# Reordering the RMSNorm, pooling, projection and diff-attention steps of a two-layer decoder trunk

## The chip, the cores and the metric

The kernel runs on the 8 cores of one Trainium2 chip, one sequence of the batch on each core, with no exchange between them. The metric is the device time of the slowest core, in microseconds. Each core has TensorE (PE: matrix products and transposes, which write to PSUM), VectorE (DVE), ScalarE (ACT), GpSimd (POOL) and SyncE (SP). Transfers are issued from the queues of SP and POOL.

## The reference, cut to what matters

Each core computes two layers over x of 2048 tokens by 1024 channels:

```python
h = rms_norm(x, attn_norm_g[l]); proj = h @ w_in[l]      # 6664 columns
# A: causal pooling, windows 2/4/8/16 over 4 groups of 128 channels
outs.append((c - lag) / cnt - u32[:, :, g])              # c = cumsum, lag = c shifted by the window
y_pool = einsum('bsgc,gcd->bsgd', stack(outs), pool_w) * pool_scale
# B: differential attention, 4 heads; QK-norm, rotary on 16 of 64 dims
a = softmax(s1) - lam * softmax(s2)                      # causal
o_diff = rms_norm(a @ v, diff_subln_g) * (1 - lam_init)
# C: forgetting attention, 8 heads; QK-norm, logits + F_t - F_s
x = x + (sum of sigmoid(gates) * branch @ w_branch) @ w_out[l]
x = x + hierarchical_moe(rms_norm(x, ffn_norm_g[l]), ...)          # 16 experts, all computed
x = x + sigmoid(rms_norm(x, ple_norm_g[l]) @ w_ple_gate[l]) * (p[l] @ w_ple[l])
```

So each layer has three RMSNorms over the 1024 channels. `rms_norm` is y = v * rsqrt(mean(v²) + 1e-6) * g.

## The kernel before, in words

The residual stream stays in SBUF as `x_sb`, 16 tiles of 128 tokens. Every operation is recorded by `A(engine, function, r=reads, w=writes)` in a graph. Each engine takes its own operations in the order in which the program records them, and the graph adds a semaphore wait for each read or write of a named buffer that another operation still uses. No planner moves anything, so the order of the recording is the order of each engine's queue. A `fence` is a tiny VectorE memset which claims old and new names of a buffer that is reused.

**RMSNorm** (`rmsnorm_to_hT`, lines 327 to 349, called three times in each layer) makes `hT`, the normed input with channels on the partitions. It has two passes over the 16 tiles. In the first, ScalarE squares a tile into one of the two `TB` buffers (L333) and VectorE sums it into one column of `sn` (L334). After the last tile, one Sqrt over all 16 columns (L335, with a load of ScalarE's function table) and one reciprocal (L337) follow. In the second pass VectorE scales a tile by its column and by the gain `g_bc` into `TB[t % 2]` (L342), TensorE transposes it in eight blocks into PSUM bank t % 2 (L345), and ScalarE copies the bank to `hT` (L347). `g_bc` lies in `TF0` and `TF1`.

**Pooling** (L424 to L466) takes 16 items, 4 channel groups by 4 blocks of 512 tokens. For an item TensorE projects 512 tokens with 8 products into bank 4 or 5 (L440), GpSimd puts the 16 columns of halo in front (L443, L445), ScalarE copies the bank to `U[0]` (L446), GpSimd saves the next halo (L447), VectorE doubles the window in g + 1 sums (L452) and subtracts (L459 or L462) into `DB`, TensorE multiplies `DB` by the group's matrix into bank 6 (L464), and ScalarE scales that into `yT` (L465). There is one `U[0]` and one `DB`.

**Attention** runs in 8 units, 4 of differential and 4 of forgetting attention ("fox"). A unit first makes Q, K and V for 2048 tokens in four groups `tg` of four tiles: `emit_M` (projections into banks of half `tg % 2`: L508 for Q and K, L511 for V), `emit_CH` (QK-norm: Square L537, sum L538, Ln L539, Exp L540, product L541, gain L545 or L548; for diff units a cast L550 and the rotary L556 to L561), and `emit_T` (eight transposes L567, the copy of QK L569, the copy of V L576 or L573 and L574). The recorded order is:

```python
emit_M(0); emit_CH(0)
for tg in range(1, 4):
    emit_M(tg); emit_T(tg - 1); emit_CH(tg)
emit_T(3)
```

Then the scores are taken in steps (q, kb), block of 512 queries by block of 128 keys: `emit_S` (two products), `emit_E` (two Exps, L611 or L620), `emit_AV` (L635 and L637, or L643), with the scores of the next step issued one step ahead. When a block of queries is done, `emit_post_a` is recorded behind the next step's Exps and `emit_post_b` two steps later. In a diff unit the banks O1, O2 (4, 5) hold the sums of values and L1, L2 (6, 7) the sums of weights. The inverse of L is taken as Exp(-Ln L) (L649 to L652), O1 and O2 are multiplied by it (L653, L654), and post_b subtracts with lambda (L670), squares (L671), sums over the channels on TensorE (L672), takes Ln and Exp (L673, L674) and scales into `yT` (L675).

The gates, the branch products, the output product and the experts follow. The change doesn't touch them. The functions that it touches:

Of the kernel before, what the change touches and what calls it, by code (L numbers as in the profile page):

```python
# [159 lines left out]
def build_program(NL, layer0):  # L160
# [35 lines left out]
    with es:  # L196
# [130 lines left out]
        def rmsnorm_to_hT(g_dram_row):  # L327
            fence(["TF0", "TF1"], ["g_bc"])
            G.dma("sp", g_bc, g_dram_row.partition_broadcast(128), w=["g_bc"], slot="g_bc")
            for t in range(NT):  # L330
                tb = TB[t % 2]
                kt = ("TB", t % 2)
                A("act", lambda e, t=t, tb=tb: e.activation(tb[:], x_sb[:, t, :], AF.Square), r=[("x", t)], w=[kt])  # L333
                A("dve", lambda e, t=t, tb=tb: e.tensor_reduce(sn[:, t:t + 1], tb[:], AX.X, ALU.add), r=[kt], w=[("sn", t)])  # L334
            A("act", lambda e: e.activation(sn[:, 16:32], sn[:, 0:16], AF.Sqrt, bias=eps_t[:], scale=1.0 / D),  # L335
              r=[("sn", t) for t in range(NT)] + ["eps_t"], w=["sn1"])
            A("dve", lambda e: e.reciprocal(sn[:, 32:48], sn[:, 16:32]), r=["sn1"], w=["sn2"])  # L337
            for t in range(NT):
# [28 lines left out]
        for li in range(NL):  # L367
# [67 lines left out]
            for g in range(4):  # L435
                wwin = 2 ** (g + 1)
                for q in range(NQ):
                    bank = 4 + (g * NQ + q) % 2
                    for k in range(8):
                        A("pe", lambda e, g=g, q=q, k=k, bank=bank, wv=wv: e.matmul(pb[bank], wv[:, k, g * 128:(g + 1) * 128], hT[:, k, qsl(q)], start=(k == 0), stop=(k == 7)),  # L440
                          r=[wk] + hT_all[4 * q:4 * q + 4], w=[("pb", bank)])
                    if q == 0:
                        A("pool", lambda e: e.memset(U[0][:, 0:16], 0.0), w=["U0"])  # L443
                    else:
                        A("pool", lambda e: e.tensor_copy(U[0][:, 0:16], halo[:]), r=["halo"], w=["U0"])  # L445
                    A("act", lambda e, bank=bank: e.copy(U[0][:, 16:528], pb[bank]), r=[("pb", bank)], w=["U0"])  # L446
                    A("pool", lambda e: e.tensor_copy(halo[:], U[0][:, 512:528]), r=["U0"], w=["halo"])  # L447
                    src, srck = U[0], "U0"
                    sh = 1
                    for step in range(g + 1):  # L450
                        dst, dstk = (U[1], "U1") if step % 2 == 0 else (U[2], "U2")
                        A("dve", lambda e, src=src, dst=dst, sh=sh: e.tensor_tensor(dst[:, sh:528], src[:, sh:528], src[:, 0:528 - sh], ALU.add),  # L452
                          r=[srck], w=[dstk])
                        src, srck = dst, dstk
                        sh *= 2
                    if q == 0:
                        A("dve", lambda e, src=src, g=g: e.tensor_tensor(src[:, 16:32], src[:, 16:32], ic16[:, g, :], ALU.mult), r=[srck, "ic16"], w=[srck])
                        A("dve", lambda e, src=src: e.tensor_tensor(DB[:, 0:16], src[:, 16:32], U[0][:, 16:32], ALU.subtract), r=[srck, "U0"], w=["DB"])
                        A("dve", lambda e, src=src, wwin=wwin: e.scalar_tensor_tensor(DB[:, 16:512], src[:, 32:528], 1.0 / wwin, U[0][:, 32:528], ALU.mult, ALU.subtract),  # L459
                          r=[srck, "U0"], w=["DB"])  # L460
                    else:
                        A("dve", lambda e, src=src, wwin=wwin: e.scalar_tensor_tensor(DB[:, 0:512], src[:, 16:528], 1.0 / wwin, U[0][:, 16:528], ALU.mult, ALU.subtract),  # L462
                          r=[srck, "U0"], w=["DB"])
                    A("pe", lambda e, g=g: e.matmul(pb[6], poolw[:, g, :], DB[:, 0:512], start=True, stop=True), r=["DB", "poolw"], w=[("pb", 6)])  # L464
                    A("act", lambda e, g=g, q=q: e.activation(yT[:, g, qsl(q)], pb[6], AF.Copy, scale=pools[:, g:g + 1]),  # L465
                      r=[("pb", 6), "pools"], w=[("yT", g, q)])  # L466
# [11 lines left out]
            for u in range(8):  # L478
# [167 lines left out]
                def emit_post_a(q):  # L646
                    if not is_fox:
                        O1, O2, L1, L2 = 4, 5, 6, 7
                        A("act", lambda e: e.activation(TF[2], pb[L1], AF.Ln), r=[("pb", L1)], w=["TF2"])  # L649
                        A("act", lambda e: e.activation(TF[2], TF[2], AF.Exp, scale=-1.0), r=["TF2"], w=["TF2"])  # L650
# [1 line left out]
                        A("act", lambda e: e.activation(TF[3], TF[3], AF.Exp, scale=-1.0), r=["TF3"], w=["TF3"])  # L652
                        A("dve", lambda e: e.tensor_tensor(TF[0], pb[O1], TF[2], ALU.mult), r=[("pb", O1), "TF2"], w=["TF0"])  # L653
                        A("dve", lambda e: e.tensor_tensor(TF[1], pb[O2], TF[3], ALU.mult), r=[("pb", O2), "TF3"], w=["TF1"])  # L654
# [271 lines left out]
```

How the kernel before makes its waits and increments, by code:

```python
            def run(e, eng):  # L119
                last = {}
                for idx in self.stream[e]:
                    op = ops[idx]
                    for d in waits[idx]:
                        Dp = ops[d]
                        if Dp["kind"] == "d":
                            eng.wait_ge(dsem[Dp["slot"]], 16 * Dp["n"])
                        else:
                            eng.wait_ge(esem[Dp["eng"]], Dp["val"])
                    if op["kind"] == "d":
                        eng.dma_start(out=op["out"], in_=op["in"]).then_inc(dsem[op["slot"]], 16)
                        last[op["slot"]] = max(last.get(op["slot"], 0), op["n"])
                    else:
                        ins = op["fn"](eng)
                        if op["signal"]:
                            ins.then_inc(esem[e], 1)
                for s, n in last.items():
                    eng.wait_ge(dsem[s], 16 * n)
```

## Time and profile before

| what | value |
|---|---|
| times of the runs shown | 4943.11 and 5381.06 us, median 5162.09 |
| the profiled execution | 4948.48 us, its span 4947.0 us |
| spans of the 8 cores | 4914.7 to 4947.0 us |
| TensorE busy | 3844.9 us, 78% of the span |
| VectorE busy | 2041.7 us, 41% |
| ScalarE busy | 1784.8 us, 36% |
| GpSimd busy | 256.3 us, 5% |
| chain that ended last | TensorE 60%, VectorE 14%, ScalarE 14%, issue 8%, DMA 3% |

Busy shares are means over stages that differ: the experts keep TensorE busy for nine tenths or more of a slice, the norms and the pooling for a third to a half. TensorE's granted clock is given as a share of full speed, 2.4 GHz. In a timeline a row stands for one instruction or for a run of alike ones ("x8"), with its start and length in us; the brackets give the idle time of its engine just before it and what ended that time. "PE PSa L464" is the TensorE instruction of line 464 that writes PSa.

### The profile page before, as it was taken

The page shows a single profiled execution, that of the slowest core. Times are in us where ns is not written, and L with a number is a line of the kernel's source. Part 1 is how long each engine was busy: PE and PEld are TensorE (multiplying, and loading weights), DVE is VectorE, ACT ScalarE, POOL GpSimd, SP SyncE. Part 2 cuts the span into 40 slices and gives each one's busy share as a digit, 9 for nine tenths or more (in the row PEclk, how much of TensorE's full clock was granted, in tenths as well). Part 3 has the DMA queues.
Part 4 walks back from the last instruction along what each step waited for, and adds up shares of the span by engine and source line. Part 5 has one row for each costly group of instructions (what it writes and reads, how often), then busy time and mean ns, then how long its engine had stood idle before and what let it go on. Part 6 is the DMA issues. An engine that isn't in the chain of part 4 may idle for free.

```text
span 4947.0 us, 58269 instructions; the slowest of 8 cores (4914.7 to 4947.0 us)
## 1 busy us (share of the span) xinstructions
PE 3844.9 (78%) x19103; PEld 1732.3 (35%) x19373; DVE 2041.7 (41%) x3010; ACT 1784.8 (36%) x3365; POOL 256.3 (5%) x347
## 2 busy tenths in 40 slices
PE   2466767776986999999655666677779969999987
PEld 1222333331433344444322333333324434444433
DVE  4323334544446333333553223344444463333345
ACT  3155556565213211211441555566651232111123
POOL 0100000000110000000001000000001100000000
PEclk9687776665997999999766778767669969999997
DMA  3100000001341421320301000000023412212203
GB/s 86 13 7 7 7 7 7 7 1 17 32 41 12 60 30 22 52 31 13 44 8 13 7 7 7 7 7 7 1 25 33 38 30 35 43 26 35 43 5 98
DMA packets 230979, 120.32 MB, mean 24 GB/s; under 512 B 139024, under 2 KB 215072, under 8 KB 230688
## 3 DMA queue, kind: packets, MB, share of 16 engines
q0 software_dynamic: 220768, 95.81, 16.5%
q1 hardware_dynamic: 9920, 20.75, 1.3%
q8 instruction: 167, 2.74, 0.2%
q14 instruction: 124, 1.02, 0.1%
HBM read 203.96 MB, written 8.39 MB: 43 GB/s over the span
## 4 chain that ended last, share of the span: by engine, by line
PE 60%; DVE 14%; ACT 14%; issue 8%; DMA 3%; ACTq 0%; DVEq 0%; POOL 0%; SPq 0%; POOLq 0%
PE PSa L819 9%; PE PSa L822 9%; PE PSa L832 9%; PE PSa L719 7%; ACT PR L620 6%; PE PSa L635 3%; PE PSa L722 3%; PE PSa L637 3%; PE PSa L812 3%; PE PSa L600 3%; PE PSa L861 2%; PE PSa L740 2%; PE PSa L440 2%; DVE TB L342 2%; DVE sm L538 2%
## 5 line engine op out<-in xcount | busy, mean ns | idle before, releaser
L819 PE MATMUL PSa<-hT,wsl 128*128 128x512 bf16 x1984 | 480.0, 381 | 24.0 <-DMA wsl<-moe_w_up 19.1
L620 ACT ACTIVATE PR<-PSa,biasu 128x256 bf16<-128x256 f32 (+1 forms) x1152 | 469.6, 459 | 77.0 <-PE PSa L600 28.9
L822 PE MATMUL PSa<-hT,wsl 128*128 128x512 bf16 x2024 | 482.1, 380 | 1.3
L825 DVE TENSOR_TENSOR TFa<-TFa,PSa 128x512 f32<-128x512 f32 x256 | 176.1, 688 | 684.8 <-PE PSa L822 668.8
L832 PE MATMUL PSa<-yT 128*128 128x512 bf16 x2008 | 441.2, 379 | 2.1
L719 PE MATMUL PSa<-hT,wsl 128*128 128x512 bf16 x1504 | 365.9, 384 | 70.9 <-DMA wsl<-w_branch 69.3
L643 PE MATMUL PSa<-PR,R 128*128 128x512 bf16 (+3 forms) x616 | 312.1, 522 | 119.5 <-ACT PR L620 65.6
L611 ACT ACTIVATE PR<-PSa 128x512 bf16<-128x512 f32 (+3 forms) x640 | 301.8, 531 | 128.5 <-PE PSa L600 128.5
L624 DVE TENSOR_TENSOR PR<-PR,tri_b 128x128 bf16<-128x128 bf16 x512 | 113.0, 225 | 558.8 <-ACT PR L620 295.2
L814 ACT COPY TFa<-PSa 128x512 f32<-128x512 f32 x128 | 74.9, 585 | 706.1 <-PE PSa L812 363.1
L635 PE MATMUL PSa<-PR,R 128*128 128x512 bf16 (+3 forms) x616 | 246.9, 405 | 100.3 <-DVE TFa L653 65.5
L600 PE MATMUL PSa<-R 64*128 64x512 bf16 (+3 forms) x1280 | 310.5, 469 | 14.6 <-ACT TFa L673 14.6
L508 PE MATMUL PSa<-wsl,hT 128*128 128x256 bf16 x2048 | 306.8, 300 | 18.9 <-DMA wsl<-w_in 10.8
L824 ACT ACTIVATE TFa<-PSa 128x512 f32<-128x512 f32 x256 | 152.8, 597 | 440.2 <-PE PSa L819 440.2
L819 PEld LDWEIGHTS PSa<-hT,wsl 128*128 128x128 bf16 x2048 | 190.4, 98 | 330.4 <-issue 120.3
L822 PEld LDWEIGHTS PSa<-hT,wsl 128*128 128x128 bf16 x2048 | 200.9, 98 | 243.4 <-issue 3.1
L832 PEld LDWEIGHTS PSa<-yT 128*128 128x128 bf16 x2048 | 200.4, 98 | 241.6
L834 DVE TENSOR_TENSOR x_sb<-x_sb,PSa 128x512 f32<-128x512 f32 x256 | 176.0, 687 | 259.3 <-PE PSa L832 259.3
L726 ACT ACTIVATE TB<-PSa 128x512 bf16<-128x512 f32 x192 | 114.6, 597 | 462.3 <-PE PSa L719 462.3
L637 PE MATMUL PSa<-PR,ones_b 128*128 128x512 bf16 (+3 forms) x624 | 250.3, 406 | 21.0 <-ACT PR L611 17.9
L719 PEld LDWEIGHTS PSa<-hT,wsl 128*128 128x128 bf16 x1536 | 151.4, 99 | 254.5 <-issue 77.4
L345 PE MATMUL PSa<-ident_b,TB 128*128 128x128 bf16 x768 | 97.1, 307 | 182.4 <-DVE TB L342 180.4
(210 smaller groups left out, 4578.8 us busy)
## 6 DMA issues: line engine op xcount, KB each, us to landing
wsl<-w_in POOLq DMA_DIRECT2D x96, 256.0 KB, 5.4
wsl<-moe_w_gate POOLq DMA_DIRECT2D x32, 512.0 KB, 6.9
wsl<-moe_w_up POOLq DMA_DIRECT2D x32, 512.0 KB, 8.7
yT<-moe_w_down POOLq DMA_DIRECT2D x32, 512.0 KB, 10.4
x_sb<-x SPq DMA_DIRECT2D x4, 2048.0 KB, 22.1
out<-x_sb SPq DMA_DIRECT2D x4, 2048.0 KB, 7.2
wsl<-w_branch POOLq DMA_DIRECT2D x48, 128.0 KB, 5.3
PR<-w_out POOLq DMA_DIRECT2D x4, 1024.0 KB, 9.2
```

Of the source, the lines that this page charges most:

```text
L508: A("pe", lambda e, t=t, k=k, tl=tl, bQ=bQ, wv=wv: e.matmul(pb[bQ[tl // 2]][:, (tl % 2) * 256:(tl % 2) * 256 + 256], hT[:, k, tsl(t)], wv[ ...
L600: A("pe", lambda e, a=a, pa=pa, kb=kb, c0=c0, N=N, q=q, sbk=sbk: e.matmul(pb[sbk[a]][:, 0:N], QK[pa, 1, tsl(kb)], QK[pa, 0, q * 512 + c0:( ...
L611: A("act", lambda e, a=a, pi=pi, N=N, sbk=sbk: e.activation(PR[:, pi, 0:N], pb[sbk[a]][:, 0:N], AF.Exp, scale=0.125), r=[("pb", sbk[a])], ...
L620: A("act", lambda e, a=a, pi=pi, lo=lo, hi=hi, c0=c0, kb=kb, qb2=qb2, sbk=sbk: e.activation(PR[:, pi, lo - c0:hi - c0], pb[sbk[a]][:, lo - ...
L635: A("pe", lambda e, ob=ob, pi=pi, kb=kb, c0=c0, N=N, nkb=nkb: e.matmul(pb[ob][:, c0:512], Vu[:, kb, 0:128], PR[:, pi, 0:N], start=(kb == 0 ...
L637: A("pe", lambda e, lb=lb, pi=pi, kb=kb, c0=c0, N=N, nkb=nkb: e.matmul(pb[lb][:, c0:512], ones_b[:], PR[:, pi, 0:N], start=(kb == 0), stop ...
L643: A("pe", lambda e, a=a, ob=ob, pi=pi, kb=kb, c0=c0, N=N, nkb=nkb: e.matmul(pb[ob][:, c0:512], Vu[:, kb, a * 128:(a + 1) * 128], PR[:, pi, ...
L719: A("pe", lambda e, k=k, q=q, bg=bg, wv=wv: e.matmul(pb[bg], wv[:, k, :], hT[:, k, qsl(q)], start=(k == 0), stop=(k == 7)), r=[wk] + hT_al ...
L819: A("pe", lambda e, k=k, q=q, fc=fc, bg=bg, wv=wv: e.matmul(pb[bg], wv[:, k, fc * 128:(fc + 1) * 128], hT[:, k, qsl(q)], start=(k == 0), s ...
L822: A("pe", lambda e, k=k, q=q, fc=fc, bu=bu, wv=wv: e.matmul(pb[bu], wv[:, k, 256 + fc * 128:256 + (fc + 1) * 128], hT[:, k, qsl(q)], start ...
L825: A("dve", lambda e, fc=fc, bu=bu: e.tensor_tensor(TF[fc], TF[fc], pb[bu], ALU.mult), r=["TF%d" % fc, ("pb", bu)], w=["TF%d" % fc])
L832: A("pe", lambda e, t=t, cg=cg, c=c, bank=bank: e.matmul(pb[bank], ACT4[:, c, tsl(t)], WD[:, c // 2, c % 2, cg * 512:(cg + 1) * 512], star ...
```

## The change

**RMSNorm** is recorded tile by tile in place of two passes. `s1(t)` squares tile t into one of two new buffers (in the space of `TF2` and `TF3`), sums it, and takes the inverse root of this tile alone as Exp(-0.5 Ln(.)), two ScalarE operations on one column. `s2(t)` scales, transposes and copies as before, but for odd t the copy to `hT` is VectorE's. The order is s1(0), s1(1), and then s2(t), s1(t+2) for each t. The fences claim `TF2` and `TF3` too.

**Pooling**: the projection of item i + 1 (`pool_M`) is recorded ahead of the sums (`pool_CH`) and the product (`pool_Y`) of item i. The product alternates between banks 6 and 7.

**Projections** of all 16 attention units: `emit_CH(tg)` is recorded ahead of `emit_T(tg - 1)`.

**Diff-attention post**: post_a takes only Ln of L1 and L2 and copies O1 and O2 to SBUF on VectorE. The two Exps and the two products stand at the start of post_b, on SBUF.

```diff
 def rmsnorm_to_hT(g_dram_row):
-    fence(["TF0", "TF1"], ["g_bc"])
+    fence(["TF0", "TF1", "TF2", "TF3"], ["g_bc", "nj0", "nj1"])
     G.dma("sp", g_bc, g_dram_row.partition_broadcast(128), w=["g_bc"], slot="g_bc")
...
+    def s1(t):
+        jk = junk[t % 2]; kj = "nj%d" % (t % 2)
+        A("act", ... e.activation(jk, x_sb[:, t, :], AF.Square), r=[("x", t)], w=[kj])
+        A("dve", ... e.tensor_reduce(sn[:, t:t + 1], jk, AX.X, ALU.add), r=[kj], w=[("sn", t)])
+        A("act", ... e.activation(sn[:, 16 + t:17 + t], sn[:, t:t + 1], AF.Ln, bias=eps_t[:], scale=1.0 / D), ...)
+        A("act", ... e.activation(sn[:, 32 + t:33 + t], sn[:, 16 + t:17 + t], AF.Exp, scale=-0.5), ..., w=[("sn2", t)])
+    def s2(t):
...
+        eng = "act" if t % 2 == 0 else "dve"
+        if eng == "act":
+            A("act", ... e.copy(hT[:, :, tsl(t)], pbb(bank)...), r=[("pb", bank)], w=[("hT", t)])
+        else:
+            A("dve", ... e.tensor_copy(hT[:, :, tsl(t)], pbb(bank)...), r=[("pb", bank)], w=[("hT", t)])
+    s1(0)
+    s1(1)
+    for t in range(NT):
+        s2(t)
+        if t + 2 < NT:
+            s1(t + 2)
+    fence(["g_bc", "nj0", "nj1"], ["TF0", "TF1", "TF2", "TF3"])
...
+    pool_M(0)
+    for i in range(len(items)):
+        if i + 1 < len(items):
+            pool_M(i + 1)
+        pool_CH(i)
+        pool_Y(i)
...
         emit_M(tg)
+        emit_CH(tg)
         emit_T(tg - 1)
-        emit_CH(tg)
...
 def emit_post_a(q):
     A("act", ... e.activation(TF[2], pb[L1], AF.Ln), ...)
-    A("act", ... e.activation(TF[2], TF[2], AF.Exp, scale=-1.0), ...)
     A("act", ... e.activation(TF[3], pb[L2], AF.Ln), ...)
-    A("act", ... e.activation(TF[3], TF[3], AF.Exp, scale=-1.0), ...)
-    A("dve", ... e.tensor_tensor(TF[0], pb[O1], TF[2], ALU.mult), ...)
-    A("dve", ... e.tensor_tensor(TF[1], pb[O2], TF[3], ALU.mult), ...)
+    A("dve", ... e.tensor_copy(TF[0], pb[O1]), r=[("pb", O1)], w=["TF0"])
+    A("dve", ... e.tensor_copy(TF[1], pb[O2]), r=[("pb", O2)], w=["TF1"])
...
 def emit_post_b(q, bk):
+    A("act", ... e.activation(TF[2], TF[2], AF.Exp, scale=-1.0), ...)
+    A("act", ... e.activation(TF[3], TF[3], AF.Exp, scale=-1.0), ...)
+    A("dve", ... e.tensor_tensor(TF[0], TF[0], TF[2], ALU.mult), ...)
+    A("dve", ... e.tensor_tensor(TF[1], TF[1], TF[3], ALU.mult), ...)
     A("dve", ... e.scalar_tensor_tensor(TF[0], TF[1], lam4[:, 5:6], TF[0], ALU.mult, ALU.add), ...)
```

## Rows read from the trace of the kernel before

**Rows 1.** The page, first line.

```profile
span 4947.0 us, 58269 instructions; the slowest of 8 cores (4914.7 to 4947.0 us)
```

**Rows 2.** Windows: stretch, length, busy time per engine, granted clock, DMA.

```profile
1542.90:1588.50 45.60, 17.08 (x163) 13.32 (x163) 39.19 (x38) 32.36 (x32) 0.00 (x0) 0.53 0.04 12
...
2498.00:2543.00 45.00, 17.40 (x180) 13.87 (x181) 38.78 (x35) 32.57 (x32) 0.00 (x0) 0.53 0.08 20
...
104.10:228.70 124.60, 60.30 (x141) 18.29 (x142) 41.91 (x69) 20.35 (x32) 18.56 (x37) 0.65 0.03 2
...
362.70:411.70 49.00, 30.50 (x290) 25.56 (x292) 22.45 (x37) 15.06 (x23) 2.62 (x3) 0.74 0.19 17
```

**Rows 3.** Timeline, first norm: start, length, engine, line, operation.

```profile
42.73 2.00 ACT L333 ACTIVATE TB<-x_sb 128x1024 bf16<-128x1024 f32 x2 [0.29 <-DVE fence_t L268]
...
43.89 2.35 DVE L334 TENSOR_REDUCE sn<-TB 128x1 f32<-128x1024 bf16 x2 [1.06 <-ACT TB L333]
...
64.17 1.28 ACT L335 ACT_TABLE_LOAD   x1 [1.40 <-DVE sn L334]
...
66.37 2.48 DVE L342 SCALAR_TENSOR_TENSOR TB<-x_sb,sn,TFa 128x1024 bf16<-128x1024 f32 x2 [0.24 <-DVE sn L337]
...
67.91 2.10 PE L345 MATMUL PSa<-ident_b,TB 128*128 128x128 bf16 x16 [32.41 <-DVE TB L342]
...
69.01 2.10 ACT L347 COPY hT<-PSa 128x1024 bf16<-128x1024 bf16 x2 [3.24 <-PE PSa L345]
```

**Rows 4.** Instruction groups of VectorE and ScalarE by shape.

```profile
L541 DVE TENSOR_TENSOR PR<-PSa,sm 128x1024 f32<-128x1024 f32 x32 | 39.2, 1225 | 27.3 <-ACT sm L540 27.3
...
L624 DVE TENSOR_TENSOR PR<-PR,tri_b 128x128 bf16<-128x128 bf16 x512 | 113.0, 225 | 558.8 <-ACT PR L620 295.2 <-ACT PR L611 252.0
...
L540 ACT ACTIVATE sm<-sm 128x16 f32<-128x16 f32 x64 | 13.8, 216 | 5.9
```

**Rows 5.** Timeline, pooling, one item of layer 0, channel group 3.

```profile
218.40 0.59 PE L464 MATMUL PSa<-R,poolw 128*128 128x512 bf16 x1 [5.09 <-DVE R L462]
...
218.78 3.62 PE L440 MATMUL PSa<-hT,wsl 128*128 128x512 bf16 x8
...
219.09 0.69 ACT L465 ACTIVATE yT<-PSa,pools 128x512 bf16<-128x512 f32 x1 [5.04 <-PE PSa L464]
...
222.55 0.58 ACT L446 COPY R<-PSa 128x512 f32<-128x512 f32 x1 [2.78 <-PE PSa L440]
...
223.24 3.13 DVE L452 TENSOR_TENSOR R<-R 128x527 f32<-128x527 f32 x4 [5.09 <-ACT R L446]
...
226.47 0.69 DVE L462 SCALAR_TENSOR_TENSOR R<-R 128x512 bf16<-128x512 f32 x1
...
227.31 0.59 PE L464 MATMUL PSa<-R,poolw 128*128 128x512 bf16 x1 [4.91 <-DVE R L462]
```

**Rows 6.** Timeline, projections of unit 1, layer 0.

```profile
376.01 1.04 ACT L550 CAST TB<-TFa 128x1024 bf16<-128x1024 f32 x1 [2.74 <-DVE TFa L548]
...
379.67 1.01 ACT L569 COPY R<-PSa 128x1024 bf16<-128x1024 bf16 x1 [2.62 <-PE PSa L567]
...
381.06 1.04 ACT L537 ACTIVATE PR<-PSa 128x1024 bf16<-128x1024 f32 x1
...
392.20 1.01 PE L511 MATMUL PSa<-wsl,hT 128*128 128x128 bf16 x8
...
396.58 1.04 PE L508 MATMUL PSa<-wsl,hT 128*128 128x256 bf16 x8
...
402.35 1.04 ACT L537 ACTIVATE PR<-PSa 128x1024 bf16<-128x1024 f32 x1
...
408.23 1.04 ACT L550 CAST TB<-PR 128x1024 bf16<-128x1024 f32 x1 [2.81 <-DVE PR L548]
```

**Rows 7.** Timeline, change of query block in unit 0.

```profile
314.38 1.08 ACT L611 ACTIVATE PR<-PSa 128x512 bf16<-128x512 f32 x2 [1.53 <-PE PSa L600]
...
317.84 0.69 ACT L673 ACTIVATE TFa<-PSa,eps_t 128x512 f32<-128x512 f32 x1 [1.86 <-PE PSa L672]
```

More of the change, by code:

```diff
@@ L327, in rmsnorm_to_hT @@
         def rmsnorm_to_hT(g_dram_row):
-            fence(["TF0", "TF1"], ["g_bc"])
+            fence(["TF0", "TF1", "TF2", "TF3"], ["g_bc", "nj0", "nj1"])
             G.dma("sp", g_bc, g_dram_row.partition_broadcast(128), w=["g_bc"], slot="g_bc")
[L330 to L338, printed above, removed]
+            junk = [TFa[:, 2, :].bitcast(BF16), TFa[:, 3, :].bitcast(BF16)]
+            def s1(t):
+                jk = junk[t % 2]
+                kj = "nj%d" % (t % 2)
+                A("act", lambda e, t=t, jk=jk: e.activation(jk, x_sb[:, t, :], AF.Square), r=[("x", t)], w=[kj])
+                A("dve", lambda e, t=t, jk=jk: e.tensor_reduce(sn[:, t:t + 1], jk, AX.X, ALU.add), r=[kj], w=[("sn", t)])
+                A("act", lambda e, t=t: e.activation(sn[:, 16 + t:17 + t], sn[:, t:t + 1], AF.Ln, bias=eps_t[:], scale=1.0 / D), r=[("sn", t), "eps_t"], w=[("sn1", t)])
+                A("act", lambda e, t=t: e.activation(sn[:, 32 + t:33 + t], sn[:, 16 + t:17 + t], AF.Exp, scale=-0.5), r=[("sn1", t)], w=[("sn2", t)])
+            def s2(t):
                 tb = TB[t % 2]
@@ L434, in build_program @@
             A("dve", lambda e: e.memset(U[2], 0.0), w=["U2"])
-            for g in range(4):
-                wwin = 2 ** (g + 1)
[L437 to L466, printed above, removed]
@@ new lines, in build_program, with pool_M, pool_CH @@
+            items = [(g, q) for g in range(4) for q in range(NQ)]
+            def pool_M(i):
+                g, q = items[i]
+                bank = 4 + i % 2
+                for k in range(8):
+                    A("pe", lambda e, g=g, q=q, k=k, bank=bank, wv=wv: e.matmul(pb[bank], wv[:, k, g * 128:(g + 1) * 128], hT[:, k, qsl(q)], start=(k == 0), stop=(k == 7)),
+                      r=[wk] + hT_all[4 * q:4 * q + 4], w=[("pb", bank)])
+            def pool_CH(i):
+                g, q = items[i]
+                wwin = 2 ** (g + 1)
+                bank = 4 + i % 2
+                if q == 0:
+                    A("pool", lambda e: e.memset(U[0][:, 0:16], 0.0), w=["U0"])
+                else:
+                    A("pool", lambda e: e.tensor_copy(U[0][:, 0:16], halo[:]), r=["halo"], w=["U0"])
+                A("act", lambda e, bank=bank: e.copy(U[0][:, 16:528], pb[bank]), r=[("pb", bank)], w=["U0"])
+                A("pool", lambda e: e.tensor_copy(halo[:], U[0][:, 512:528]), r=["U0"], w=["halo"])
+                src, srck = U[0], "U0"
+                sh = 1
+                for step in range(g + 1):
+                    dst, dstk = (U[1], "U1") if step % 2 == 0 else (U[2], "U2")
+                    A("dve", lambda e, src=src, dst=dst, sh=sh: e.tensor_tensor(dst[:, sh:528], src[:, sh:528], src[:, 0:528 - sh], ALU.add),
+                      r=[srck], w=[dstk])
+                    src, srck = dst, dstk
+                    sh *= 2
+                if q == 0:
+                    A("dve", lambda e, src=src, g=g: e.tensor_tensor(src[:, 16:32], src[:, 16:32], ic16[:, g, :], ALU.mult), r=[srck, "ic16"], w=[srck])
+                    A("dve", lambda e, src=src: e.tensor_tensor(DB[:, 0:16], src[:, 16:32], U[0][:, 16:32], ALU.subtract), r=[srck, "U0"], w=["DB"])
+                    A("dve", lambda e, src=src, wwin=wwin: e.scalar_tensor_tensor(DB[:, 16:512], src[:, 32:528], 1.0 / wwin, U[0][:, 32:528], ALU.mult, ALU.subtract),
+                      r=[srck, "U0"], w=["DB"])
+                else:
+                    A("dve", lambda e, src=src, wwin=wwin: e.scalar_tensor_tensor(DB[:, 0:512], src[:, 16:528], 1.0 / wwin, U[0][:, 16:528], ALU.mult, ALU.subtract),
+                      r=[srck, "U0"], w=["DB"])
@@ new lines, in pool_Y @@
+            def pool_Y(i):
+                g, q = items[i]
+                yb = 6 + i % 2
+                A("pe", lambda e, g=g, yb=yb: e.matmul(pb[yb], poolw[:, g, :], DB[:, 0:512], start=True, stop=True), r=["DB", "poolw"], w=[("pb", yb)])
+                A("act", lambda e, g=g, q=q, yb=yb: e.activation(yT[:, g, qsl(q)], pb[yb], AF.Copy, scale=pools[:, g:g + 1]),
+                  r=[("pb", yb), "pools"], w=[("yT", g, q)])
+            pool_M(0)
[4 more added lines that the diff above has]
+                pool_Y(i)
@@ L649, in emit_post_a @@
                         A("act", lambda e: e.activation(TF[2], pb[L1], AF.Ln), r=[("pb", L1)], w=["TF2"])
[L650 removed]
                         A("act", lambda e: e.activation(TF[3], pb[L2], AF.Ln), r=[("pb", L2)], w=["TF3"])
[L652 to L654 removed]
+                        A("dve", lambda e: e.tensor_copy(TF[0], pb[O1]), r=[("pb", O1)], w=["TF0"])
+                        A("dve", lambda e: e.tensor_copy(TF[1], pb[O2]), r=[("pb", O2)], w=["TF1"])
                     else:
```

13 lines of the change are left out of this document (9 added, 4 removed).

## The prediction

> **What bounds the kernel now.** I read the spans of the cores first: the profiled execution takes 4948.48 us and its span 4947.0 us [rows 1], so 1.5 us lie around it and the sum is made against 4948.5. Of the two times shown, 4943.11 is its neighbour and 5381.06 is not; their median of 5162.09 describes neither, and my time belongs to the lower level. Next came the windows by stage. The reader should see that the change touches only stages in which no engine is full: six norms of about 45.6 us, pooling twice at 124.6 us, and the projections of 16 attention units, 49.0 us in unit 1 [rows 2]. Then the timelines inside these stages, for the order in which an engine takes its queue, and last the groups, for durations. The long stages (experts, gates, output products) keep their instructions and are left at what they take.
>
> What the norm window shows is two passes. VectorE is busy 39 of 45 us and ScalarE 32 to 33 [rows 2]. In each pass both run ahead of one another: Square and row sum alternate over two buffers, then scaling, transposes and copies run over two buffers and two banks. The price of the scheme is one pause between the passes, with a 1.28 us table load [rows 3].
>
> The property on which everything rests is that an engine holds its queue in program order. In unit 1 ScalarE stood idle for 2.62 us before the QK copy, waiting for the transposes, although the Square behind it had its input: its projections stand ahead of those transposes on TensorE. That Square began at 381.06, after the copies [rows 6].
>
> **The norm, six times.** In the new order s2(t) precedes s1(t+2). ScalarE's queue is then copy(t), Square(t+2), Ln, Exp for an even t, and VectorE's is scale(t), sum(t+2), scale(t+1), copy(t+1), sum(t+3). Square(t+2) is behind copy(t), which needs the transposes of t, which need scale(t). sum(t+2) stands right behind scale(t) and needs that Square. So VectorE, the busiest engine here, waits out the whole trip, and scale(t+1) is queued behind the wait, with TensorE behind it. For the odd tile VectorE waits for the transposes itself before its copy. I walk two tiles start to start, from [rows 3]: scale and hand-over to TensorE 1.54 (66.37 to 67.91), eight transposes and hand-over 1.10 (67.91 to 69.01), copy 1.05 (2.10/2), Square and hand-over 1.16 (42.73 to 43.89), sum 1.17 (2.35/2), scale 1.54, transposes 1.10, VectorE's copy 0.70, sum 1.17. That is 10.5 us for two tiles, in series.
>
> Ln, Exp and the Square of the odd tile take 0.3 + 0.2 + 1.2 [rows 3, 4] and end under scale(t+1), its transposes and its copy (3.3); if that cover were gone they would add what exceeds it.
>
> VectorE's copy of 1,024 bf16 values from PSUM does not occur before. A pass of 1,024 fp32 values that reads PSUM takes 1.22 [rows 4]; one of 512 takes 0.69 [rows 5], which it would cost if two 16-bit values go at a time. Between these two a value costs 0.53/512 = 1.04 ns and the pass 0.16 besides, so 128 values would take 0.29; the 128-wide bf16 product takes 0.225 [rows 4], which is half the price per value. The nearest row in type is that one, so I take 0.70, with 1.22 as the upper end. The Trainium skill (VectorE: DVE Perf Modes, The perf-mode tier table) says that a copy reading PSUM runs at most at twice the base rate and a tensor-tensor pass there at the base rate. By that page the sum is the one below; by the 1.22 row it is 27 us more.
>
> The lead is fence 0.2, Square 1.16, sum 1.3, table load 1.28, Ln and Exp 0.6, Square 1.16, sum 1.17: 6.9. Seven cycles of 10.5 make 73.5. The tail is 1.24 + 1.54 + 1.10 + 0.70 = 4.6. Together 85.0 against 45.6 (the window of the second norm, and the mean of the six [rows 2]), so +39.4 each and **+236** in all (219 if the queued passes overlap by 0.1 at four of the joints; 263 with the 1.22 copy). TensorE already transposes at a granted clock of 0.53 [rows 2], close to the lower of its levels (1.2 GHz), so it has little left to lose.
>
> VectorE's closing fence used to follow the last scale; it now follows the last copy, some 2.1 us nearer to the stage's end. It releases loads that the next stage waits for after four of the norms (lambda twice, the embedding loads twice): **+8**. With Ln and Exp in place of Sqrt, the table that the forget gates and the router need is loaded already, and 4 loads of 1.28 leave the path: **-5**. SyncE's and GpSimd's queues keep their order.
>
> **Pooling, twice.** Now an item is M, copy, sums, product, scaled copy, and TensorE's M waits behind the product of the item before it: 8.91 us from product to product [rows 5]. Afterwards M(i+1) runs under the sums of item i. What stays in series is the product and its hand-over 0.69, the scaled copy 0.6 (ahead of the next copy in ScalarE's queue), the copy of U 0.69, four sums 3.23, the subtraction to the product 0.84: 6.05 for the last channel group [rows 5]. Each group before has one sum of 0.8 less: 5.2, 4.4, and 3.6 for the first, where TensorE's own M and product of 3.8 to 4.0 come to be late. Sixteen items, the first group at 3.9, make 78; the first M, the small edge passes of four items and the tail add 8.5. So 86.5 for 124.6 [rows 2]: **-76** for both layers (-70 with slower hand-overs, -82 with TensorE at its higher clock). Single U and DB buffers keep it from going further. The weight load for unit 0 is issued by GpSimd behind the last halo copy before and after, so its wait is unchanged.
>
> **Projections, 16 units.** CH(tg) moves ahead of the copies of T(tg-1) on ScalarE only. What it gains is the first Square, at 377.05 (the cast ends) instead of 381.06: -4.0 [rows 6]. What it costs: M(tg+1) needs the V bank that T(tg-1) empties, and that copy now waits behind Square, Ln, Exp and the cast, themselves waiting for VectorE. A period is then Square to cast 5.88, cast 1.04 (408.23 - 402.35), two copies 1.5, hand-over 0.15, the rest of M from its V product to its last Q product 5.42 (392.20 to 397.62, begun at the lower clock), 0.15: 14.1, against 21.29/2 now (381.06 to 402.35) [rows 6]. Two periods: 28.2 - 21.3 - 4.0 = +2.9 for a diff unit, +23 for eight; with M at the higher clock all through, +2. Fox units have no cast and one gain pass less in front of the copies; the same terms give -1.0 to +1.6 a unit. I take 0, with -8 to +13 for eight.
>
> **Diff-attention post.** VectorE's two copies free O1 and O2 without the two Exps, and TensorE resumes sooner. But Exp, Exp, two products and the lambda pass now stand ahead of the Square in post_b, and ScalarE's next scores queue behind that. ScalarE's passes between the two ends are the same ones, so only its stalls count: now 1.53 and 1.86 [rows 7]; then three VectorE passes of 0.7 with hand-overs, less one Exp, 1.9, and 0.65 for the sum over channels. That is 0.85 less at each of 24 block changes, and -20. Against it, TensorE idles some 2.8 us in the new place and runs the next two steps at half clock, up to 2 us each time, +48. I take **0**, and -20 to +28. At a unit's end the order of the chain is the same: 0.
>
> Sum: 236 + 8 - 5 - 76 + 23 = +186, **5135 us**, 3.8% longer. The ends of all terms give 5062 and 5208.
>
> **Rivals.** First, *not slower*: the norm overlaps as its order suggests. The place is ScalarE's copy(t) and Square(t+2); if Square gets past the copy, a cycle loses 1.10 + 1.05 + 1.16 and part of a hand-over and costs 6.9, and the total falls by 42 cycles of 3.6 to 4984, within 2%. The point from which it decides is a cycle of 8.4 us, where the total is 99 us, 2% of the time and about what a measurement of this kernel can tell from no change. For it: two buffers of everything. Against it: the held queue of [rows 6]. Chance 0.08. The Trainium skill (Perfetto Trace Analysis, Identifying the Most-Contended Engine) takes the engine with the highest occupancy as the limit; by that rule VectorE's 39 us with eight copies of 0.7 would set the norm at 45, and the total, as an estimate, would be about 4890. The old order agrees with it, with VectorE busy for 0.86 of the window [rows 2]; no row shows it for a queue that waits on its own copies.
>
> Second, *tables*: Ln and Exp sit in different tables and alternate, two loads of 1.28 a tile. Then Exp to Square is no longer covered, a cycle grows by 1.9, and 42 cycles and six leads give 5222. Against it: 64 pairs of Ln and Exp in the projections leave 5.9 us of idle time before Exp in all [rows 4], where one load alone would be 82. Chance 0.05.
>
> Third, *the copy and the clock*: VectorE's copy at 1.22 and every new idle of TensorE paid in full, 27 + 28 + 13 more: 5203. It is the upper part of my forecast's own bounds and has no chance of its own.
>
> **How the numbers follow.** Forecast with its bounds 0.82, the first rival 0.08, tables 0.05, the rest for what I don't see. The range 5060 to 5210 leaves out the first two rivals. Faster by over 2% needs the first rival and a gain elsewhere that no row shows: 0.02. Within 2% 0.09, slower 0.89.
>
> **What would show it.** In the profile after: norm windows of 80 to 90 us with VectorE busy about 45; before the sum an idle of VectorE that ends with Square, some 3 us for each even tile; pooling windows near 86 us; in unit 1 the V product late behind ScalarE's copy; ScalarE idle before the Square of post_b. If a norm window stays below 62 us, the walk through the queues is wrong. If the pooling window is over 100 us, a buffer that I took as free is not.

## The result, and the profile after

The changed kernel is slower. Its profiled execution takes 5107.87 us, with a span of 5106.3 us; the median of the kernel before is 4950.0 us over ten executions, and the ratio is 1.0318 (95% interval 1.0273 to 1.0362). Executions in which the cores of a die were held at a lower clock are left out of every time and ratio here but the medians, which leaves one execution for each run of an experiment. Seven executions of the changed kernel remain, and they lie between 5107.58 and 5116.74 us, so a difference of under some 10 us between two single times says nothing; where it matters below, the length of the stages is compared instead.

I read the stages out of the timelines of both kernels: a norm from the last addition to x ahead of it (the very first: from its first Square) to its last copy to `hT`, then up to the first projection of unit 0 (forget gates and pooling), each unit from its first projection M to its first scores S, and from there to the next M.

| stage | before | after | difference | forecast |
|---|---|---|---|---|
| six norms, each | 45.0 to 46.9 | 81.1 to 82.0 | +215.3 | +236 |
| last `hT` copy to first M, twice | 145.6, 141.6 | 104.3, 99.1 | -83.7 | -76 |
| M to S, eight diff units | 389.4 | 425.4 | +35.9 | +23 |
| M to S, eight fox units | 316.0 | 321.7 | +5.8 | 0 |
| S to next M, eight diff units | 654.9 | 645.2 | -9.8 | 0 |
| all else (by difference) | | | -4.2 | +3 |
| span | 4947.0 | 5106.3 | +159.3 | +186 |

The windows after, columns as in [rows 2]: the first norm, the second norm, first `hT` to M, and M to S of unit 1.

```profile
43.85:125.25 81.40, 16.99 (x164) 13.46 (x165) 43.46 (x41) 32.64 (x57) 0.00 (x0) 1.00 0.03 10
1552.52:1634.07 81.55, 16.59 (x144) 12.85 (x145) 43.50 (x41) 32.65 (x57) 0.00 (x0) 0.51 0.02 7
125.25:229.60 104.35, 51.91 (x249) 20.88 (x247) 46.88 (x100) 19.64 (x35) 17.37 (x37) 0.79 0.13 12
364.33:417.88 53.55, 32.36 (x290) 27.20 (x290) 22.35 (x37) 14.95 (x23) 2.63 (x3) 0.75 0.16 15
```

In a norm VectorE is busy for 43.5 us, some 4 us more than before, and ScalarE for 32.6 us, as before [rows 2], and yet the window is 36 us longer. No engine became full; they take turns. The timeline of two tiles in the first norm shows the turns, to be held against the two passes of [rows 3]:

```profile
53.00 1.01 ACT L351 COPY hT<-PSa 128x1024 bf16<-128x1024 bf16 x1 [1.86 <-PE PSa L347]
53.91 1.06 ACT L335 ACTIVATE TFa<-x_sb 128x1024 bf16<-128x1024 f32 x1
55.07 1.22 DVE L336 TENSOR_REDUCE sn<-TFa 128x1 f32<-128x1024 bf16 x1 [3.42 <-ACT TFa L335]
56.20 1.28 DVE L344 SCALAR_TENSOR_TENSOR TB<-x_sb,sn,TFa 128x1024 bf16<-128x1024 f32 x1
...
57.62 1.01 PE L347 MATMUL PSa<-ident_b,TB 128*128 128x128 bf16 x8 [4.72 <-DVE TB L344]
58.74 0.69 DVE L354 COPY hT<-PSa 128x1024 bf16<-128x1024 bf16 x1 [1.26 <-PE PSa L347]
59.35 1.21 DVE L336 TENSOR_REDUCE sn<-TFa 128x1 f32<-128x1024 bf16 x1
60.48 1.27 DVE L344 SCALAR_TENSOR_TENSOR TB<-x_sb,sn,TFa 128x1024 bf16<-128x1024 f32 x1
...
61.90 1.01 PE L347 MATMUL PSa<-ident_b,TB 128*128 128x128 bf16 x8 [3.26 <-DVE TB L344]
63.00 1.01 ACT L351 COPY hT<-PSa 128x1024 bf16<-128x1024 bf16 x1 [1.76 <-PE PSa L347]
63.91 1.06 ACT L335 ACTIVATE TFa<-x_sb 128x1024 bf16<-128x1024 f32 x1
```

Each row begins within 0.15 us of the end of the one above: copy, Square, sum, scale, transposes, VectorE's copy, sum, scale, transposes, copy. From Square to Square it is 10.0 us for two tiles. The rows to look at are the Square at 53.91, which depends on nothing but `x_sb` and starts only when the copy ahead of it in ScalarE's queue is through, and VectorE's sum at 55.07, 3.42 us idle behind that Square. The page says the same in one row: TensorE's idle time before the transposes is 399.8 us, against 182.4 before.

```profile
L347 PE MATMUL PSa<-ident_b,TB 128*128 128x128 bf16 x768 | 97.1, 307 | 399.8 <-DVE TB L344 399.6
...
L542 PE MATMUL PSa<-wsl,hT 128*128 128x128 bf16 x2048 | 188.7, 246 | 141.2 <-ACT R L607 96.2
```

The second row is the V product, which waits 96.2 us in all for ScalarE's copy of V (L607). In unit 1, where [rows 6] stand before:

```profile
378.04 1.05 ACT L581 CAST TB<-TFa 128x1024 bf16<-128x1024 f32 x1 [2.75 <-DVE TFa L579]
378.99 1.02 ACT L568 ACTIVATE PR<-PSa 128x1024 bf16<-128x1024 f32 x1
...
386.84 0.59 ACT L607 CAST R<-PSa 128x512 bf16<-128x512 f32 x1
387.57 1.01 PE L542 MATMUL PSa<-wsl,hT 128*128 128x128 bf16 x8 [4.31 <-ACT R L607]
...
393.21 1.02 ACT L568 ACTIVATE TFa<-PSa 128x1024 bf16<-128x1024 f32 x1 [5.78 <-PE PSa L539]
...
400.86 0.59 ACT L607 CAST R<-PSa 128x512 bf16<-128x512 f32 x1
401.60 1.01 PE L542 MATMUL PSa<-wsl,hT 128*128 128x128 bf16 x8 [6.72 <-ACT R L607]
402.40 1.92 PE L539 MATMUL PSa<-wsl,hT 128*128 128x256 bf16 x8
...
408.70 1.02 ACT L568 ACTIVATE PR<-PSa 128x1024 bf16<-128x1024 f32 x1 [7.25 <-PE PSa L539]
```

The first Square does start straight behind the cast. The periods that follow are 14.2 and 15.5 us, where it was 10.65 before [rows 6]. All eight diff units have one such pair: 14.2 to 14.5 and 15.3 to 15.5 us.

Pooling gained. In channel group 3 a product now follows a product after 5.93 us in place of 8.91 [rows 5]:

```profile
209.50 0.49 PE L488 MATMUL PSa<-R,poolw 128*128 128x512 bf16 x1 [2.58 <-DVE R L482]
209.79 3.50 PE L455 MATMUL PSa<-hT,wsl 128*128 128x512 bf16 x8
210.09 0.69 ACT L489 ACTIVATE yT<-PSa,pools 128x512 bf16<-128x512 f32 x1 [4.76 <-PE PSa L488]
210.68 0.58 ACT L466 COPY R<-PSa 128x512 f32<-128x512 f32 x1
211.35 3.13 DVE L472 TENSOR_TENSOR R<-R 128x527 f32<-128x527 f32 x4 [2.00 <-ACT R L466]
...
215.43 0.38 PE L488 MATMUL PSa<-R,poolw 128*128 128x512 bf16 x1 [2.14 <-DVE R L482]
```

M (L455) runs from 209.79 to 213.29 us, beside the copies and the sums (L472) and no longer in front of them. What is left in the period is the scaled copy, the copy of U right behind it, the sums and the product.

### The profile page after: what moved, and what is told of

Same layout as the page of the kernel before. It is cut to its first block, busy times and chain, and to the rows that moved or that the text cites. A ratio compares the mean times of both kernels' runs of the same rounds, so it can differ in the third digit from the quotient of the medians.

```text
span 5106.3 us, 58698 instructions; the slowest of 8 cores (5081.1 to 5106.3 us)
## 1 busy us (share of the span) xinstructions
PE 3873.8 (76%) x19373; PEld 1751.1 (34%) x19373; DVE 2104.9 (41%) x3116; ACT 1760.9 (34%) x3499; POOL 253.9 (5%) x347
## 4 chain that ended last, share of the span: by engine, by line
PE 61%; ACT 14%; DVE 12%; issue 9%; DMA 3%; ACTq 0%; DVEq 0%; POOL 0%; SPq 0%; POOLq 0%
PE PSa L852 9%; PE PSa L855 9%; PE PSa L865 9%; PE PSa L752 7%; ACT PR L651 5%; PE PSa L539 4%; PE PSa L755 3%; PE PSa L666 3%; PE PSa L845 3%; PE PSa L894 2%; DVE TB L344 2%; PE PSa L668 2%; PE PSa L773 2%; PE PSa L631 2%; PE PSa L542 2%
## 5 line engine op out<-in xcount | busy, mean ns | idle before, releaser
L852 PE MATMUL PSa<-hT,wsl 128*128 128x512 bf16 x2048 | 488.4, 382 | 19.7 <-DMA wsl<-moe_w_up 19.7
L855 PE MATMUL PSa<-hT,wsl 128*128 128x512 bf16 x2048 | 485.5, 380 | 0.0
L752 PE MATMUL PSa<-hT,wsl 128*128 128x512 bf16 x1536 | 369.2, 384 | 62.7 <-DMA wsl<-w_branch 62.7
L674 PE MATMUL PSa<-PR,R 128*128 128x512 bf16 (+3 forms) x640 | 328.2, 527 | 104.5 <-ACT PR L651 54.5
L347 PE MATMUL PSa<-ident_b,TB 128*128 128x128 bf16 x768 | 97.1, 307 | 399.8 <-DVE TB L344 399.6
L539 PE MATMUL PSa<-wsl,hT 128*128 128x256 bf16 x2048 | 328.7, 314 | 18.8 <-DMA wsl<-w_in 10.8
L631 PE MATMUL PSa<-R 64*128 64x512 bf16 (+3 forms) x1280 | 310.2, 466 | 14.5 <-ACT TFa L706 14.5
L852 PEld LDWEIGHTS PSa<-hT,wsl 128*128 128x128 bf16 x2048 | 190.4, 98 | 330.3 <-issue 120.2
L542 PE MATMUL PSa<-wsl,hT 128*128 128x128 bf16 x2048 | 188.7, 246 | 141.2 <-ACT R L607 96.2
L666 PE MATMUL PSa<-PR,R 128*128 128x512 bf16 (+3 forms) x640 | 253.4, 400 | 44.9 <-ACT PR L642 17.7
L855 PEld LDWEIGHTS PSa<-hT,wsl 128*128 128x128 bf16 x2048 | 200.9, 98 | 243.6 <-issue 3.5
```

The costliest lines, as they stand in the source:

```text
L539: A("pe", lambda e, t=t, k=k, tl=tl, bQ=bQ, wv=wv: e.matmul(pb[bQ[tl // 2]][:, (tl % 2) * 256:(tl % 2) * 256 + 256], hT[:, k, tsl(t)], wv[ ...
L542: A("pe", lambda e, t=t, k=k, tl=tl, bV=bV, wv=wv: e.matmul(pb[bV][:, tl * 128:(tl + 1) * 128], hT[:, k, tsl(t)], wv[:, k, 256:384], start ...
L631: A("pe", lambda e, a=a, pa=pa, kb=kb, c0=c0, N=N, q=q, sbk=sbk: e.matmul(pb[sbk[a]][:, 0:N], QK[pa, 1, tsl(kb)], QK[pa, 0, q * 512 + c0:( ...
L666: A("pe", lambda e, ob=ob, pi=pi, kb=kb, c0=c0, N=N, nkb=nkb: e.matmul(pb[ob][:, c0:512], Vu[:, kb, 0:128], PR[:, pi, 0:N], start=(kb == 0 ...
L674: A("pe", lambda e, a=a, ob=ob, pi=pi, kb=kb, c0=c0, N=N, nkb=nkb: e.matmul(pb[ob][:, c0:512], Vu[:, kb, a * 128:(a + 1) * 128], PR[:, pi, ...
L752: A("pe", lambda e, k=k, q=q, bg=bg, wv=wv: e.matmul(pb[bg], wv[:, k, :], hT[:, k, qsl(q)], start=(k == 0), stop=(k == 7)), r=[wk] + hT_al ...
```

## The experiments

My theory: the norm is slow because ScalarE's copy(t) is recorded ahead of Square(t+2), the projections because V's copy is recorded behind the whole QK-norm, and both are questions of order, not of work. The rivals: the added work (a copy on VectorE, Ln and Exp for each tile) or TensorE's clock. Each edit below is made to the changed kernel.

**The copy two places later** (`e1_late_copy`). The work stays, only the place in the queues changes:

```diff
     s2(t)
     if t + 2 < NT:
         s1(t + 2)
+    s3(t)          # the copy of tile t to hT, taken out of s2
```

> The changed kernel with one difference: the copy of tile t to hT is recorded behind s1(t+2) in place of ahead of it, so the same operations stand on the same engines in another order. Theory (the queues of ScalarE and VectorE put the trip scale, transposes, copy, Square, sum in series): a pair of tiles falls from 10.05 to about 6.85 us, a norm window from 81.5 to about 59, the execution from 5108 to about 4975. Rival (the added work is the cost: eight copies more on VectorE, 32 one-column operations on ScalarE): the work is all there still, so the norm stays above 75 us and the execution above 5070.

Measured: 4975.4 us. The norms take 59.4 to 59.9 us. Two tiles of the second norm:

```profile
1545.36 1.04 ACT L335 ACTIVATE TFa<-x_sb 128x1024 bf16<-128x1024 f32 x1
1546.50 1.22 DVE L336 TENSOR_REDUCE sn<-TFa 128x1 f32<-128x1024 bf16 x1
...
1547.81 0.30 ACT L337 ACTIVATE sn<-sn,eps_t 128x1 f32<-128x1 f32 x1 [1.42 <-DVE sn L336]
...
1548.31 0.99 ACT L353 COPY hT<-PSa 128x1024 bf16<-128x1024 bf16 x1
...
1550.37 1.22 DVE L336 TENSOR_REDUCE sn<-TFa 128x1 f32<-128x1024 bf16 x1 [1.45 <-ACT TFa L335]
...
1552.18 1.04 ACT L335 ACTIVATE TFa<-x_sb 128x1024 bf16<-128x1024 f32 x1
```

The sum of the even tile, which had waited 3.42 us for its Square, no longer waits (no bracket at 1546.50); that of the odd tile now waits 1.45, and two tiles take 6.82 us, Square to Square. The same instructions in another order: 132 us less. So the added work isn't what most of the loss comes from. Some 14 us a norm remain above the two passes of before. In these rows ScalarE waits 1.42 us for the sum before each Ln, with the next copy or Square queued behind it, so the two operations that were added for each tile have a part in what remains; how large a part, no run tells.

**All copies on ScalarE** (`e2_act_copies`).

```diff
-    eng = "act" if t % 2 == 0 else "dve"
+    eng = "act"
```

> The changed kernel with all copies to hT on ScalarE, none on VectorE. Theory: the odd tile then takes the way of the even tile, 5.73 in place of 4.28 us, so a pair costs 11.45 us, a norm about 91.5, the execution about 5168: slower although VectorE has less to do. Rival (VectorE's added copies are the cost): eight copies of 0.69 us leave each norm, 76 us, and the execution falls to about 5075.

Measured: 5165.1 us, norms of 92.0 to 92.9 us; one tile takes 5.73 us, the even half of the cycle above. The half with VectorE's copy is 4.3. So that copy is a gain, and taking it for the cause would have gone the wrong way.

**V's copy ahead of the QK-norm** (`e3_v_early`). The copy of V is split off `emit_T`:

```diff
     emit_M(tg)
+    emit_V(tg - 1)
     emit_CH(tg)
     emit_T(tg - 1)
...
+emit_V(3)
 emit_T(3)
```

> The changed kernel with the copy of V taken out of emit_T(tg-1) and recorded ahead of emit_CH(tg); the transposes and the copy of QK stay behind CH(tg). Theory (the projections of group tg+1 wait for the V bank, whose copy stands behind QK-norm on ScalarE): from the first projection to the first score a diff unit falls from 53.5 to about 42.5 us and a fox unit from 41 to about 35, both below the 49 and 39.4 of the kernel before; the execution falls from 5108 to about 4972. Rival (the late copy of QK, or TensorE's clock, sets the unit): within 1 us of 53.5 and 41.

Measured: 4942.88 us, 165 us less, more than I expected: M to S is 322.5 us over the diff units and 255.3 over the fox units, 67 and 61 below the kernel before. Unit 1:

```profile
364.63 0.58 ACT L610 CAST R<-PSa 128x512 bf16<-128x512 f32 x1
365.11 1.03 ACT L568 ACTIVATE PR<-PSa 128x1024 bf16<-128x1024 f32 x1
...
370.78 1.04 PE L539 MATMUL PSa<-wsl,hT 128*128 128x256 bf16 x8
...
371.94 1.00 ACT L600 COPY R<-PSa 128x1024 bf16<-128x1024 bf16 x1
372.84 0.59 ACT L610 CAST R<-PSa 128x512 bf16<-128x512 f32 x1
373.32 1.04 ACT L568 ACTIVATE TFa<-PSa 128x1024 bf16<-128x1024 f32 x1
...
381.47 1.04 ACT L568 ACTIVATE PR<-PSa 128x1024 bf16<-128x1024 f32 x1
```

A period is 8.2 us, and the copies and the Square stand in ScalarE's queue with no idle time between them. M runs ahead: its rows from 370 us on are 1.04 (Q and K) and 0.61 us (V) for eight products, at a granted clock of 1.00 (370 to 378 us), where the changed kernel had 1.92 and 1.06 at one of 0.50 (402.4 to 407.5 us). I had expected only the wait for the bank to go; the slow products that follow each wait went with it. So the reordering lacked one thing, that the bank's release moves too. Whether V's copy alone, moved ahead in the order of before, would have given as much, no run tells.

**The norm of before** (`e4_old_norm`): the two passes put back, all else as changed.

> The changed kernel with the RMSNorm of before; pooling, projections and post stay changed. If the norm alone makes the kernel slower, six windows of 81.5 us go back to 45.6 and the execution to about 4895, below the 4950 of before, since pooling gives back 80 and the projections cost 42. If the stages lean on each other (clock, transfers), it stays off that by more than 15 us.

Measured: 4890.83 us, 217 us less, with the kernel before at 4942.89 us beside it. So the rest of the change is worth -52 us, and the norm alone turned it into a loss.

**The post of before** (`e5_old_post`): Exp straight behind each Ln and the products from PSUM, as in the diff's removed lines.

> The changed kernel with the post-processing of the diff units as before (Exp straight behind each Ln, products from PSUM). Theory: the post edit alone gave the 9.8 us that the eight diff attention stages lost (from first S to the next unit's first M: 81.9 us on average before, 80.6 after), so undoing it costs +10: about 5118 us, and these stages go back to 80.6 to 83.8 us. Rival: the 9.8 us came from the reordered projections (their last copies end later and overlap with the first scores); then the stages stay at 80 to 81 us and the time at 5105 to 5110.

Measured: 5115.1 us, which is among the changed kernel's own times and decides nothing; the diff attention stages sum to 649.7 us. Nine kernels that keep the new post and a new order of the projections (the changed one among them) lie between 640.2 and 645.2, so the 4.5 us are just outside what that sum varies by.

**The order of projections of before** (`e9_old_proj`):

```diff
     emit_M(tg)
-    emit_CH(tg)
     emit_T(tg - 1)
+    emit_CH(tg)
```

> The changed kernel with the order of the projections as before (T of the group before ahead of CH). Theory: the reordering alone made M to S longer by 35.9 us over the eight diff units and by 5.8 over the fox units, because the V bank is emptied behind CH on ScalarE and M waits for it at the lower clock; so these stages return to 49 and 39.5 us each and the time to about 5066 us. The undoing of the post edit alone moved the diff attention stages by 4.5 of the 9.8 us; if the reordering gave the other 5.3, they lengthen by that here, and the time is about 5071. Rival: the longer M comes from what precedes it (the norm and pooling leave TensorE at another clock), not from the order; then M to S stays at 53 us and the time within 5 us of 5108.

Measured: 5067.4 us. M to S goes back to 385.2 us (diff) and 317.0 (fox), so the rival falls: with the changed norm and pooling still ahead of them, the units take no longer than before (the diff units 4.2 us less). The diff attention stages take 651.3 us, 6.1 more. The post and the order each give some part of the 9.8 us; by these two runs 4.5 and 6.1, and finer than some 3 us the split stays open.

**A second U and DB** (`e6_two_U`).

```diff
 pool_M(0)
+pool_U(0)                       # copy of bank to U[i % 2], taken out of pool_CH
 for i in range(len(items)):
     if i + 1 < len(items):
         pool_M(i + 1)
+        pool_U(i + 1)
     pool_CH(i)
     pool_Y(i)
```

> The changed kernel with a second U and DB buffer in pooling, and the copy of U(i+1) recorded ahead of the sums of item i, so also ahead of its scaled copy on ScalarE. Theory: the period of an item (4.6 us on average after the change) is the series copy of U, sums, subtraction, product, scaled copy, held by ScalarE's queue and the single U; without it VectorE's sums (1.5 us for the first channel group to 3.9 for the last) or M with the product (about 3.2) set the period: the 74.7 us from first to last pooling product become some 54, twice, so about 5067 us. Rival: TensorE is the limit already, since M runs at the lower clock (eight products in 3.6 us, and 0.6 for the pooling product with a hand-over): 4.3 an item, 69 us, and about 5096 us.

Measured: 5055.3 us. From first to last product it is 50.5 and 51.6 us (74.7 and 75.1 after the change), and in the last channel group VectorE's queue is full, as these rows of layer 0 show:

```profile
189.80 0.70 DVE L492 SCALAR_TENSOR_TENSOR R<-R 128x512 bf16<-128x512 f32 x1
190.43 3.12 DVE L482 TENSOR_TENSOR R<-R 128x527 f32<-128x527 f32 x4
...
193.72 0.69 DVE L492 SCALAR_TENSOR_TENSOR R<-R 128x512 bf16<-128x512 f32 x1 [0.17 <-DVE R L482]
194.33 3.13 DVE L482 TENSOR_TENSOR R<-R 128x527 f32<-128x527 f32 x4
```

That is 3.9 us an item. So the single U and ScalarE's order were the limit (the run doesn't tell one from the other), and TensorE wasn't.

**All together** (`e8_all_old_norm`: V early, two U, the norm of before; `e7_all_acc` and again `e10_all_acc_timed`: the same with a norm in which the Square also gives the sum). The core of that norm:

```diff
-A("act", ... activation(jk, x_sb[:, t, :], AF.Square) ...)
-A("dve", ... tensor_reduce(sn[:, t:t + 1], jk, AX.X, ALU.add) ...)
+A("act", ... activation(jk, x_sb[:, t, :], AF.Square, accum_out=sn[:, t:t + 1]) ...)
...
+rs(a, b)        # Ln and Exp over the columns of two or four tiles
+s2(t); s1 or rs of a later tile; s3(t - 1)
```

> The same kernel as the one with the accumulated Square, but with the norm as it was before the change (two passes). Theory: 4943 less 41 less the 217 us that the changed norm cost: about 4685 us, so that the two-pass norm without any pipelining by hand stands 55 us above the accumulated one. Rival: the first M of a stage after the norm depends on how the norm ends, and the sum is off by over 15 us.

> The changed kernel with V's copy ahead of CH, the two U buffers, and a norm with three edits: the sum of squares is taken by the Square itself (its accumulator output, so VectorE's row sum is gone), Ln and Exp are run for two or four tiles at a time, and the copy of tile t-1 is recorded behind the scaling of tile t. Theory: the costs add up, so 4943 (V's copy early) less 41 (pooling) less the norm: two tiles then cost ScalarE 2 x 1.05 + 1.0 + some 0.4 for Ln and Exp and VectorE 2 x 1.28 + 0.69, 3.5 us, so 28 us with a lead of 5 and a tail of 3 make 36 in place of 81.4, -272 in all: about 4630 us. Rival: the Square with an accumulator takes longer than the 1.02 us of the plain one (0.3 more: 4660 us), or the gains don't add, since removed stretches overlap (above 4700 us).

> The combined kernel with the accumulated Square, timed again for an interval. Theory: the gains add, so an execution in which no core is held back takes 4600 to 4612 us, 0.931 of the kernel before. Rival: 4606.84 was a lucky low value; then such executions lie above 4630 us.

Measured: 4669.98 us with the old norm, 15 us below the sum of 4685, where its rival begins; 4606.84 and, timed again, 4603.24 us with the accumulated Square, with the kernel before at 4949.34 (the median of its set) and 4941.38 us (the lowest beside the second timing) beside them: 0.931 and 0.932, faster than both kernels. The norms take 34.3 to 34.7 us, the second of them:

```profile
1394.75:1429.11 34.36, 16.82 (x164) 13.53 (x165) 24.78 (x26) 27.99 (x51) 0.00 (x0) 0.55 0.04 16
```

```profile
1409.35 1.05 ACT L334 ACTIVATE TFa<-x_sb 128x1024 bf16<-128x1024 f32 x1
...
1410.31 0.19 ACT L334 ACTIVATION_READ_ACCUMULATOR TFa<-x_sb 128x1 f32 x1
1410.40 1.04 ACT L334 ACTIVATE TFa<-x_sb 128x1024 bf16<-128x1024 f32 x1
```

ScalarE is now busy for 28.0 of 34.4 us. The accumulator has to be read, 0.19 us, but from Square to Square it is 1.05 us here, against 1.0 for the plain one (2.00 for two in [rows 3]), and VectorE's 1.2 us sum is gone. The gains did add: 4942.88 less the 52.6 that the second U gave by itself and the 281.9 by which the six norms are shorter is 4608. My sum of 4630 was 23 to 27 us high, 12 of them (and 12 of the 15 above) because it took 41 for the second U, and 10 in the norms (47.0 for 45.4 each, six times).

## Which step of the prediction failed, and what held

**The step that failed** is the price of the norm's cycle. Two tiles were to take 10.5 us and took 10.0, so the largest term of the sum was +236 us and measured +215.3, below its own lower end of 219. Two more terms lie outside their bounds, the projections of the diff units (+35.9 for +23) and pooling (-83.7 for -76, with -82 as the end). The norm and pooling went the way that was forecast, and the projections waited where it was forecast; only the slow products behind their longer wait were missed. That the time, 5108, came within 27 us of 5135 is in part luck: the projections cost 19 us more than the sum has for them, and the norm, pooling, the post and the rest 45 us less.

**The base.** The sum was made against 4948.5 us and not against the 5162.09 of the two times shown, and the median of ten executions is 4950.0. Against 5162 the same 5135 would be 0.5% less, the other way from what was measured; against 4948.5 it meant 3.8% more, and 3.2% was measured. The time lies in the range of 5060 to 5210.

**The norm: the mechanism held, the size was a tenth high.** The order of the queue, the idle time of VectorE ended by Square (3.42 us, "some 3"), the windows (81 to 82 us, "80 to 90") and VectorE's 43.5 us busy ("about 45") are as written. The cycle is 0.5 us short of its sum, and the steps from start to start show where. Scale and hand-over to TensorE, taken as 1.54 from the one row behind 32.41 us of idle time on TensorE [rows 3], are 1.42 in the rows above, twice. The other 0.3 us lie where one pass stands queued behind another on the same engine: Square starts 0.91 us behind the start of the copy (1.05 in the sum), the sum 0.61 behind VectorE's copy (0.70), the scale 1.13 behind the sum (1.17), twice. In these four places the next pass begins 0.08 to 0.10 us before the other's end: Square at 53.91 with the copy ending at 54.01, scale at 56.20 with the sum ending at 56.29. The Trainium skill (Perfetto Trace Analysis, DVE / Act Engine Instruction) says that a reported end includes the acknowledgement of the writes, and that the next instruction may begin to fetch before that; these rows agree. I had kept 219 as the lower end for this, and 215.3 is below it.

VectorE's copy from PSUM took 0.69 us, where I took 0.70 from the nearest row in type; the 1.22 of the fp32 row, and with it the third rival, is out. By the Trainium skill (VectorE: DVE Perf Modes, The perf-mode tier table) such a copy runs at most at twice the base rate; 0.69 beside the 1.22 agrees.

**The rivals.** Square didn't get past the copy; 4984 for that case is near what the late copy then gave (4975.4), so the price of the first rival was right and its condition wasn't met. The rule of the most contended engine, set beside it in the prediction, fails here: VectorE is the busiest engine of the norm and is busy for 0.53 of it. That ScalarE and VectorE are strictly first in, first out is what the Trainium skill says (Perfetto Trace Analysis, Tensor Engine Instruction), and the late copy agrees with it. Tables don't alternate: 16 pairs of Ln and Exp a norm and one load.

**Pooling: right, 8 us short.** The last group's item is 5.93 us for 6.05; the window from the first M to the last scaled copy is 82.3 us in layer 0 and 82.4 in layer 1, for the forecast 86.5, and the stage gave -83.7 for -76, just past the -82 that I kept for TensorE at its higher clock. The single U and DB were named as what keeps it from going further, and the second pair shows that.

**Projections: right place, too small.** The period was to be 14.1 us; the first is 14.2, the second 15.5. My price was worked out from a single M that began at the lower clock and recovered [rows 6]. In the second period the idle time before it is 6.72 us in place of 4.31, and the products then take 1.92 and 1.06 us for eight up to 407.5, six us in place of 2.5. So the two periods take 29.7 us in unit 1 where the sum has 28.2, and the term is +35.9 for +23, past the bound of 23, which I had set as if the 14.1 were the worst. The fox units, +5.8, lie inside their bounds.

**Post: inside its bounds.** -9.8 for 0 (-20 to +28). The feared idle time of TensorE is there, before the product of post_b, and so are ScalarE's 1.91 us before the Square, forecast as 1.9 in place of the 1.53 of [rows 7]:

```profile
297.93 0.63 ACT L704 ACTIVATE TB<-TFa 128x512 bf16<-128x512 f32 x1 [1.91 <-DVE TFa L703]
298.71 0.58 PE L705 MATMUL PSa<-TB,ones_b 128*128 128x512 bf16 x1 [2.69 <-ACT TB L704]
```

Since the term came out negative, the steps behind it can't have cost all of the up to 2 us each that I allowed; neither their cost nor what VectorE's early copies gave back was measured by itself. And the -9.8 isn't the post alone: by the two runs that undo one part each, the order of the projections has a share of it.

**What wasn't measured.** The later fence and the table loads (+8 and -5) lie inside other stages. The traces count 18 table loads before and 14 after, the four fewer that were forecast; all that the table doesn't name sums to -4.2 us.
